# Unit 2 of two matrix products split in two halves, and a running sum of squares ahead of a modulated product

### What does this kernel compute?

```python
def rms_norm_2(x, g):
    y = x * rsqrt(mean(x * x, axis=-1) + EPS)
    return y * g

def swiglu(u, w_gate, w_up, w_down):
    return (silu(u @ w_gate) * (u @ w_up)) @ w_down      # 1024 -> 2816 -> 1024

mod = (silu(c) @ w_ada + b_ada).reshape(b, 3, 3, 1024)   # shift, scale, gate of three sublayers

def sublayer(h, i, fn, resid_w):
    u = rms_norm_2(h, norm_pre[i]) * (1.0 + scale_i) + shift_i
    return h + resid_w * gate_i * rms_norm_2(fn(u), norm_post[i])

h = sublayer(h, 0, lambda u: swiglu(u, ...), 0.5)        # products "glu1_up" and "glu1_down"
h = sublayer(h, 1, lambda u: token_mixer(u, ...), 1.0)   # begins with u @ w_in, product "mix_in"
```

### What was edited?

`next_halves_hi` and `next_halves_lo` make unit 2 of `glu1_up` and `mix_in` in two halves of 128 x 1024, so that VectorE subtracts the first while ScalarE rounds the second. They stand ahead of the product's loop, which has its first turn peeled (`late=True`) and leaves unit 2 out of it. With that, whatever the first turn does with the results of unit 0 (in `glu1_up` the SiLU on ScalarE, in `mix_in` the copy on VectorE) comes behind the two halves on its engine. In `gained_tile`, used by `glu1_down`, the addition of the previous tile's squares comes ahead of the wait for a tile and its product, and not behind them. The counts that two later calls wait for (`first_half_lo`) are raised to match.

```diff
+            def next_halves_hi(name):
+                pair = GEMMS[name]["first"] // 2 + 1
+                act.wait_ge(raw_landed[0], pair * 16 + 16)
+                act.wait_ge(unit_done, pair * 2 + 1)
+                nc.scalar.activation(w_hi[0][:, 0:UNIT // 2], raw[0][:, 0:UNIT // 2], ACT.Copy).then_inc(half_hi, 1)
+                nc.scalar.activation(w_hi[0][:, UNIT // 2:UNIT], raw[0][:, UNIT // 2:UNIT], ACT.Copy).then_inc(hi_ready, 1)
...
                 act.preload_act_table_set(SILU)
-                gemm("glu1_up", evac)
+                next_halves_hi("glu1_up")
+                gemm("glu1_up", evac, late=True)
...
-            gemm("mix_in", k=0)
+            next_halves_hi("mix_in")
+            gemm("mix_in", k=0, late=True)
...
+            def next_halves_lo(name, n):
+                dve.wait_ge(half_hi, n)
+                V.tensor_tensor(w_lo[0][:, 0:UNIT // 2], raw[0][:, 0:UNIT // 2], w_hi[0][:, 0:UNIT // 2].bitcast(F32), ALU.subtract)
+                dve.wait_ge(hi_ready, GEMMS[name]["first"] + 3)
+                V.tensor_tensor(w_lo[0][:, UNIT // 2:UNIT], raw[0][:, UNIT // 2:UNIT], w_hi[0][:, UNIT // 2:UNIT].bitcast(F32),
+                                ALU.subtract).then_inc(lo_ready, 1)
...
             def gained_tile(i, name):
 
                 def evac(it, s, pair):
+                    if s > 0 and not (s == 2 and type(it) is int and it == KD // 2 - 1):
+                        add_square(name, it, s - 1)
                     if s < 2:
                         read_wait(pair, s)
                         dve.wait_ge(tile_sq, it * 2 + (TILE_SQ[name] + s + 1))
                         k = bass.ds(it * 2 + s, 1)
                         V.tensor_scalar(y_raw[:, k, :], ps[:, 2 * s:2 * s + 1, 0:SEQ], mod_g[:, i, k], None, ALU.mult).then_inc(banks_free[s], 1)
-                    if s > 0 and not (s == 2 and type(it) is int and it == KD // 2 - 1):
-                        add_square(name, it, s - 1)
...
-                gemm("glu1_up", evac, ada="glu1_up")
+                next_halves_lo("glu1_up", 3)
+                gemm("glu1_up", evac, late=True, ada="glu1_up")
...
-            first_half_lo(3)
+            first_half_lo(4)
...
-            gemm("mix_in", qkv_out, k=0, ada="mix_in", unroll_last=True)
+            next_halves_lo("mix_in", 5)
+            gemm("mix_in", qkv_out, k=0, late=True, ada="mix_in", unroll_last=True)
...
-            first_half_lo(4)
+            first_half_lo(6)
```

### What did one profiled run look like?

How to read it: one execution, slowest core, us unless ns; L and a number is a source line. 1 busy time by engine, 2 the same in 40 slices (tenths; PEclk the granted TensorE clock), 3 DMA queues, 4 the chain that set the end, 5 groups by cost and what they waited for, 6 DMA issues and landing times.

```text
span 1401.0 us, 28543 instructions
## 1 busy us (share of the span) xinstructions
PE 1341.5 (96%) x11385; PEld 1292.0 (92%) x11385; DVE 981.4 (70%) x1352; ACT 620.0 (44%) x694; POOL 73.9 (5%) x103
## 2 busy tenths in 40 slices
PE   7999999999999998999999899999799999899998
PEld 6998899999999887999999899999799899899986
DVE  6665578887667765788876677776786547886644
ACT  5265454434244244544433444433434565544433
POOL 3000000000001000000000011100010000000000
PEclk9999999999999999999999999999999999999999
DMA  7641155557856333555577588897385245475543
GB/s 209 209 149 61 61 184 178 190 180 212 225 157 207 113 102 120 164 185 188 184 200 220 177 273 269 260 258 229 105 272 185 91 151 181 157 238 181 187 167 120
DMA packets 243803, 252.16 MB, mean 180 GB/s; under 512 B 4809, under 2 KB 228300, under 8 KB 243732
## 3 DMA queue, kind: packets, MB, share of 16 engines
q1 hardware_dynamic: 232464, 211.96, 48.4%
q0 software_dynamic: 11072, 39.14, 8.2%
q10 hardware_dynamic: 196, 0.06, 0.0%
HBM read 250.08 MB, written 1.05 MB: 179 GB/s over the span
## 4 chain that ended last, share of the span: by engine, by line
PE 80%; DVE 8%; ACT 6%; issue 4%; DMA 1%; DVEq 0%; ACTq 0%; SPq 0%
PE ps L2114 63%; PE ps L2738 4%; ACT w_hi L444 3%; DVE w_lo L1054 2%; PE ps L2138 2%; PE ps L2327 1%; PE ps L2338 1%; DVE proj L1074 1%; DMA raw<-in_ffn_w_down 1%; PE ps L2082 1%; PE ps L2262 1%; PE ps L2289 0%; PE ps L2509 0%; PE ps L2192 0%; PE ps L2379 0%
## 5 line engine op out<-in xcount | busy, mean ns | idle before, releaser
L2114 PE MATMUL ps<-x_hi,w_hi 128*128 128x272 f32 (+2 forms) x2080 | 600.7, 289 | 10.4 <-DVE w_lo L1054 4.2
L1054 DVE TENSOR_TENSOR w_lo<-raw,w_hi 128x2048 fp32r<-128x2048 f32 (+1 forms) x187 | 447.9, 2395 | 210.1 <-ACT w_hi L444 209.2
L2114 PE MATMUL ps<-x_lo,w_hi 128*128 128x272 f32 (+2 forms) x2080 | 592.6, 285 | 0.0
L2114 PE MATMUL ps<-x_hi,w_lo 128*128 128x272 f32 (+2 forms) x2080 | 592.5, 285 | 0.0
L444 ACT ACTIVATE w_hi<-raw 128x2048 fp32r<-128x2048 f32 (+1 forms) x187 | 373.2, 1996 | 413.5 <-PE ps L2114 356.6
L2114 PEld LDWEIGHTS ps<-x_hi,w_hi 128*128 128x128 f32 x2080 | 393.6, 189 | 14.5 <-issue 10.8
L2114 PEld LDWEIGHTS ps<-x_lo,w_hi 128*128 128x128 f32 x2080 | 393.9, 189 | 0.3
L2114 PEld LDWEIGHTS ps<-x_hi,w_lo 128*128 128x128 f32 x2080 | 394.1, 189 | 0.0
L2114 PE MATMUL ps<-g_hi,w_hi 128*128 128x256 f32 (+2 forms) x576 | 164.4, 285 | 5.0 <-DVE g_lo L1784 2.3
L2114 PE MATMUL ps<-g_hi,w_lo 128*128 128x256 f32 (+2 forms) x576 | 163.2, 283 | 0.0
L2114 PE MATMUL ps<-g_lo,w_hi 128*128 128x256 f32 (+2 forms) x576 | 162.9, 283 | 0.0
(11 more groups left out here) (364 smaller groups left out, 1458.1 us busy)
## 6 DMA issues: line engine op xcount, KB each, us to landing
raw<-in_ffn_w_gate SPq DMA_DIRECT2D x44, 1024.0 KB, 5.1
raw<-in_ffn_w_up SPq DMA_DIRECT2D x44, 1024.0 KB, 5.1
v_tok<-in_w_ada POOLq DMA_DIRECT2D x72, 512.0 KB, 4.5
raw<-in_ffn_w_down SPq DMA_DIRECT2D x24, 1408.0 KB, 7.0
raw<-in_w_in SPq DMA_DIRECT2D x20, 1024.0 KB, 5.1
raw<-in_hgrn_w_in SPq DMA_DIRECT2D x16, 1024.0 KB, 5.4
raw<-in_fox_w_in SPq DMA_DIRECT2D x15, 1024.0 KB, 5.5
raw<-in_ffn_w_down SPq DMA_DIRECT2D x11, 1024.0 KB, 4.9
```

The source lines that it names most:

```text
L1054: V.tensor_tensor(w_lo[s][:, 0:size], raw[s][:, 0:size], w_hi[s][:, 0:size].bitcast(F32), ALU.subtract).then_inc(lo_ready, 1)
L2114: ins = T_.matmul(dst, w[:, kt, m * P:(m + 1) * P], x[:, kt, 0:T], start=(kt == 0 and i == 0), stop=(kt == kts - 1 and i == 2))
```

### How fast was the old version?

| | before |
|---|---|
| median of 3 runs | 1406.4 us (1405.15 to 1407.89) |
| the profiled execution: time, span | 1402.71 us, 1401.0 us |
| mean granted TensorE clock | 0.991 |
| TensorE busy | 1341.5 us, 96% of the span |
| VectorE busy | 981.4 us, 70% |
| ScalarE busy | 620.0 us, 44% |
| TensorE's waits for `w_lo` from the end of `ffn1_down` on | 3.0 us in all, 3 times, longest 1.5 us |

### Did it help?

Change in run time: -0.35%.

| | before | after |
|---|---|---|
| median of 7 runs each | 1406.39 us (1404.90 to 1408.45) | 1401.23 us (1398.69 to 1404.38) |
| ratio, 95% interval | | 0.9965 [0.9952, 0.9978], 3.1 to 6.8 us less |
| the profiled execution: time, span | 1402.71, 1401.0 us | 1404.38, 1402.7 us |
| its mean granted TensorE clock | 0.991 | 0.989 |
| the same two kernels again, 35 and 12 runs | 1406.02 us | 1402.59 us, ratio 0.9975 [0.9963, 0.9986] |

The profiled execution after is the longest of its seven runs, and that of before, 1402.71 us, is shorter than all seven of its kernel, so the two spans must not be subtracted. The stretches around the change can be compared.

The account below looks back on a forecast made before the run. The prediction took TensorE, busy 96% of the span, as the bound, so only its stops count; savings of 1.3, 0.1 and 0.9 us sum to 2.3 us, giving 1404.1 us, between 1402.3 and 1405.9 us.

Parts of the forecast that it names:

- TensorE is busy 96% of the span, so only its stops count: Whole kernel: time can be saved only where TensorE stops, and the change acts on three of those stops.
- First gated layer: Ahead of unit 2 of `glu1_up`: halves made before the SiLU shorten TensorE's 1.52 us stop, saving 1.3 us.
- the SiLU behind the halves holds nothing: In `glu1_up`: the SiLU, moved behind the halves, ends near 792.9 and does not hold the second half, ending near 793.7.
- Mixing layer: Ahead of unit 2 of `mix_in`: the shorter chain of halves saves 0.1 us, as a copy now follows them.
- the copy that empties unit 0's banks becomes the last condition: In `mix_in`: the 0.69 us copy stands behind both halves, ending near 1006.75; the old subtraction ended at 1006.78.
- The squares of the previous tile added ahead of the last product of `glu1_down`: End of `glu1_down`: the 0.42 us addition done earlier lets TensorE's sums start at once, 0.9 us saved on the path.
- nothing takes the gain back behind `mix_in`: After the changed places: VectorE's spare time per pair of units stays as it was, so the 2.3 us saved remains.
- The way to a slower kernel: Peeled turns: longer code makes ScalarE or VectorE wait for instructions, say 2.8 us per product, about 1409.7 us; slower 0.06.

### Why the prediction of 1404.1 us was wrong

The prediction said 2.3 us less, between 1402.3 and 1405.9 us; measured were 1401.2 us, 5.2 us less, and 1402.6 us in a second set.

**The main cause of the measured gain** is that three stops on the path became shorter by 2.5 us in all, 0.2 us more than predicted. The stop of TensorE ahead of unit 2 fell from 1.52 to 0.38 us in the first gated layer and from 1.06 to 0.72 us in the mixing layer, and the step from the last product to the scaling behind it fell from 3.00 to 2.00 us. With further matmuls in TensorE's long stops, so that the granted clock was 1.00 around the change in both kernels, the traces before and after differ by 2.4 us, all of it at these three places (1.14, 0.97 and 0.32 us); a wait for weights elsewhere, which differs from run to run, is taken out. Runs of the two kernels with like clock differ by 2.6 to 3.4 us.

**The step that failed is "TensorE is busy 96% of the span, so only its stops count".** It gave the 96% the same time on both sides, with no term for the clock that TensorE is granted in them, and the range of 1.8 us to each side left no room for one. The other 2.7 us lie there, for the larger part. Seventy runs of the kernel before lie between 1402.2 and 1411.1 us, and follow their granted clock: 1407.7 us at 0.986 to 0.988, 1403.3 us at 0.991 and 0.992, about 1.2 us per 0.001. The seven runs after showed 0.9907 in the mean, the runs of before in the later sets 0.9892; that is an estimated 1.8 us (0.0015 at 1.2 us per 0.001) on top of 2.5. The clocks of the first seven runs of before are not known, so this stays an estimate, and the 0.9 us left of the 5.2 are not assigned. That the first seven runs met a high clock was at least in part chance: twelve more runs of the same changed kernel had a mean clock of 0.9895 and a median of 1402.6 us, which lies inside the range. A second thing that moves one execution was seen: at the start of the down product TensorE's stop was 2.27 us in one execution and 1.21 us in another of the same kernel, as its weights landed later or earlier.

**That low clock comes from stops is shown:** 80 matmuls of no use, put into four stops of 2.8 to 3.6 us, raised the mean clock from 0.9893 to 0.9953 and made the kernel before 4.4 us faster (1404.95 to 1400.55 us). Low clock was not gone in all runs: two of twelve still showed 0.993 or less, and six of twelve with the change. The Trainium skill, "TensorE: Matmul & The Clock Gate", Part 1, says the same in general: "the default state is throttled, and activity releases the throttle"; the runs here agree.

**Whether the change itself raises the clock stays open.** Over all runs it was 0.9899 with the change and 0.9892 without, worth about 0.8 us; with TensorE kept busy the sign is the other way, 0.9943 against 0.9953. With the order of the squares changed alone it was 0.9881 against 0.9889. Shorter stops may well have some effect, but no run here separates it from chance.

The terms, one by one:
- First gated layer, 1.3 us predicted, 1.14 us measured. The halves took 1.06 and 1.22 us as read. The prediction had the second half end about when TensorE finishes unit 1; it ended 0.14 us later, and TensorE started 0.24 us after that, which makes the 0.38 us that are left of the stop. Two things made the gain: the SiLU no longer stands ahead of the rounding (rounding began 0.50 us after it before), and the halves cut the chain from the start of the rounding to the end of the subtraction from 4.22 to 3.52 us. It was right that the SiLU behind the halves holds nothing: it ended at 795.58, the second half at 796.61.
- Mixing layer, 0.1 us predicted, 0.34 us measured. It was right that the copy that empties unit 0's banks becomes the last condition: the stop now ends with the copy. The size was off for two reasons. TensorE started 0.06 us after the copy's end, whereas it had started 0.27 us after the subtraction's end before. And the chain of halves and copy was 4.05 us long, 0.19 us shorter than the 4.24 us of the old one, because each operation began up to 0.1 us before the one ahead of it ended; the prediction's own ends, 1006.75 and 1006.78 us, made it 0.03 us.
- The squares of the previous tile added ahead of the last product of `glu1_down`, 0.9 us predicted, 1.0 us measured, and by the mechanism named: the addition left the path to TensorE's sums, and the scaling then came right behind the half of `w_lo` (0.91 us of VectorE idle gone). That half did not start sooner: it began 0.86 us after the product in both, and now waits 0.38 us for its `w_hi`.
- That nothing takes the gain back behind `mix_in`: right. At equal clock the 324 us from unit 2 of `mix_in` to the last down product were the same within 0.02 us.
- The way to a slower kernel, longer code that makes an engine wait for instructions, did not show: with the halves in the first gated layer alone the kernel took 1404.67 us against 1406.02 us, and neither its trace nor that of the whole change has a new stop of TensorE there.

### What carries over to other kernels?

Where an engine stops for a buffer that two other engines fill one after the other, filling it in two halves lets them overlap; here that took 0.7 to 0.8 us off a chain of 4.2 us. Look at what used to run in that wait, since it now stands behind the halves and can become the new last condition, as the 0.69 us copy did. When single changes are worth 0.1 to 0.2%, read them in the trace as stops with their releasers, and set run times against the granted clock before comparing medians: here the clock moved a kernel by more than the change did. TensorE's stops have a second price, the low clock behind them, and here matmuls of no use in four stops were worth 4.4 us (2.1 to 6.6 us by the interval of the ratio), as much as the whole change.

### What did the runs show of the hardware?

- A stop of 2.8 us of TensorE, ahead of the mixing layer, was followed by low clock in some executions and not in others of the same kernel: the first 66 matmuls of the mixing layer took 8.03 us in one trace of the kernel before and 9.30 us in another, and 8.04 and 10.70 us in two of the kernel after.
- Work of no use made the kernel faster: 80 matmuls more, in stops of TensorE of 2.8 to 3.6 us, 4.4 us less (ratio 0.9969 [0.9953, 0.9985]).
- The load of one 1408 KB block of weights took 9.36 us in one execution and 8.27 us in another of the same kernel; from its landing to the matmul that waits behind it passed 8.32 and 8.34 us.
- Splitting costs little here: ScalarE 1.91 us for 128x2048 and 1.06 + 1.05 us for the halves, VectorE 2.29 us and 1.23 + 1.22 us, and an operation begins up to 0.1 us before the one ahead of it on its engine ends.
